# First attention of a two-block kernel: inverse softmax sums spread through memory, values made for two query tiles at once

## What was changed

The diagonals, the product of ones and its copy go. VectorE writes the inverse sums of two tiles next to each other; the DMA queue of SyncE stores them in a buffer in memory and loads them back, each head's 256 numbers broadcast over 64 partitions. The transposed exponentials of two tiles lie side by side in one buffer per head, and the value products of both tiles are made together behind the second tile, 256 columns wide where both tiles have the key block. The products go through banks 6 and 7 by turns, and VectorE scales 256 columns in one instruction. The lists of steps change with this: both groups of transposes come first, then the scores, then the values.

```diff
@@
-            ("negc", [ATT_H, S]), ("xs", [P, ST, D]), ("gates", [P, KT, S]), ("memkv", [2, P, 1024]))}
+            ("negc", [ATT_H, S]), ("xs", [P, ST, D]), ("gates", [P, KT, S]), ("memkv", [2, P, 1024]), ("inverse", [2 * ST, 2, P, 2]))}
@@
-        self.pt = [k.at(at, HALF) for at in pt]
-        self.on, self.diag = (k.at(on, 2, P), None) if diff else (None, k.at(on, 2, 2, P))
+        if diff:
+            self.pt, self.on = [k.at(at, HALF) for at in pt], k.at(on, 2, P)
+        else:
+            self.pt, self.spread = [k.at(at, ST, 2, P) for at in pt], [k.at(at, 2 * P) for at in on]
@@
-        "pe": "V0:0 R:-1 C:2 V1:0 V2:0",
-        "dve": "N:0 V0:0 M0:2 V1:0 M1:2 A:-1",
-        "act": "X0:1 V0:0 R:-1 D:0 V1:0 X1:1",
+        "pe": "T0:0 T1:0 C:2 W:0",
+        "dve": "N:0 T0:0 M0:2 T1:0 M1:2 A:-2",
+        "act": "X0:1 T0:0 T1:0 X1:1",
         "pool": "C:2",
-        "sp": "C:2",
+        "sp": "C:2 R:0",
@@
-        kinds = {"C": (Scores,), "M0": (Biased, (0,)), "M1": (Biased, (1,)), "X0": (Exponentials, (0,)), "X1": (Exponentials, (1,)), "N": (Normalise,),
-                 "V0": (Values, 0), "V1": (Values, 1), "V2": (Values, 2), "D": (Diagonals,), "R": (Spread,), "A": (ScaleAcross,)}
+        kinds = {"C": (Scores,), "M0": (Biased, (0,)), "M1": (Biased, (1,)), "X0": (Exponentials, (0,)), "X1": (Exponentials, (1,)), "N": (Inverted,),
+                 "T0": (TurnedAcross, 0), "T1": (TurnedAcross, 1), "W": (ValuesAcross,), "R": (SpreadRows,), "A": (ScaleAcross,)}
@@
-                    if not 0 <= at <= last or name == "V2" and len(self.groups(*divmod(at, ST))) < 3:
+                    if not 0 <= at <= last or name == "T1" and at % ST < 4 or name in "WRA" and at % 2 == 0:
@@
-class Diagonals(AttentionStep):
...
-class Spread(AttentionStep):
...
+class TurnedAcross(AttentionStep):
+    def __init__(self, k, of, i, iq, n):
+        super().__init__(k, of, i, iq)
+        self.groups = of.groups(i, iq)[2 * n:2 * n + 2]
...
+    def place(self, g, h, first, m):
+        return self.of.pt[h][:, first:first + m, self.iq % 2, :], self.k.ps[:, 4 + g % 2, 0:m * P].rearrange("p (a b) -> p a b", a=m)
+
+    def free(self, engine):
+        of = self.of
+        if was := of.before(self.i, self.iq, 1 + self.iq % 2):
+            engine.wait_ge(*self.s.valued.at((of.id, *was)))
...
+class Inverted(AcrossStep):
+    def dve(self, dve):
+        s, of, i, iq = self.s, self.of, self.i, self.iq
         for h in range(2):
+            dve.wait_ge(*s.exped.at((of.id, i, iq, h)))
+            dve.reciprocal(self.inverse[:, h, iq % 2:iq % 2 + 1], of.stat(iq, h)[:, 2:3]).then_inc(*s.inverted.up((of.id, i, iq, h)))
+
+class SpreadRows(AcrossStep):
+    def sp(self, sp):
+        s, of, n = self.s, self.of, self.n
+        rows = self.k.scratch["inverse"][n]
+        sp.wait_ge(*s.inverted.at((of.id, self.i, self.iq, 1)))
+        sp.dma_start(rows.rearrange("h p c -> p h c"), self.inverse).then_inc(*s.dma_inverse.up(n, 16))
+        if n > 1:
+            sp.wait_ge(*s.scaled_out.at((of.id, n - 2)))
+        sp.wait_ge(*s.dma_inverse.at(n))
+        for h in range(2):
+            sp.dma_start(self.spread[64 * h:64 * h + 64], rows[h].rearrange("p c -> (p c)").partition_broadcast(64)).then_inc(*s.dma_across.up((n, h), 16))
+
+class ValuesAcross(AcrossStep):
+    def pe(self, pe):
+        k, s, of, i, iq, b = self.k, self.s, self.of, self.i, self.iq, self.bank
+        k.bank_free(pe, b)
+        for g, _, first, _ in of.groups(i, iq - 1) + of.groups(i, iq):
+            pe.wait_ge(*s[of.copied(g)].at((of.id, g)))
+        heads = [(h, slice(64 * h, 64 * h + 64)) for h in range(2)]
+        both = lambda j, h, o, **at: pe.matmul(k.ps[o, b, 0:2 * P], of.v(i, j)[:, o], of.pt[h][:, j, :, :].rearrange("p a b -> p (a b)"), **at)
+        one = lambda j, c, h, o, **at: pe.matmul(k.ps[o, b, c * P:(c + 1) * P], of.v(i, j)[:, o], of.pt[h][:, j, c, :], **at)
...
+            for j in (*range(iq - 1), iq, iq - 1):
+                for h, o in heads:
+                    ins = one(j, 1, h, o, start=False, stop=False) if j == iq else both(j, h, o, start=(j == 0), stop=(j == iq - 1))
+        ins.then_inc(*s.valued.up((of.id, i, iq)))
+        k.free[b] = ("scaled_out", (of.id, self.n))
+
+class ScaleAcross(AcrossStep):
+    def dve(self, dve):
+        k, s, of, n, iq = self.k, self.s, self.of, self.n, self.iq
+        dve.wait_ge(*s.valued.at((of.id, self.i, iq)))
+        dve.wait_ge(*s.dma_across.at((n, 1)))
+        across = lambda a, names: a.rearrange(f"p ({names}) -> p a b", a=2)
+        dve.tensor_tensor(across(of.out(self.i)[:, (iq - 1) * P:(iq + 1) * P], "a b"), across(k.ps[:, self.bank, 0:2 * P], "a b"),
+                          across(self.spread, "b a"), ALU.mult).then_inc(*s.scaled_out.up((of.id, n)))
```

More of the change, by code:

```diff
@@ L1888, in pe @@
         if self.valued:
-            (self.values if of.diff else self.values_across)(pe)
+            self.values(pe)
     def values(self, pe):
@@ L1902, in values @@
         k.free[b] = ("scaled_out", (of.id, i, iq))
[L1904 to L1919, removed]
     def act(self, act):
@@ L1985 @@
-class Spread(AttentionStep):
+class TurnedAcross(AttentionStep):
+    def __init__(self, k, of, i, iq, n):
+        super().__init__(k, of, i, iq)
+        self.groups = of.groups(i, iq)[2 * n:2 * n + 2]
     def pe(self, pe):
         k, s, of, i, iq = self.k, self.s, self.of, self.i, self.iq
-        b = of.out_bank(iq)
-        pe.wait_ge(*s.diagonal.at((of.id, i, iq)))
-        for h in range(2):
[L1993 to L2001, removed]
@@ L2004 @@
-class ScaleAcross(AttentionStep):
-    def dve(self, dve):
[L2006 to L2009, removed]
+        for g, h, first, m in self.groups:
+            if first == 0:
+                pe.wait_ge(*s.exped.at((of.id, i, iq, h)))
+            k.bank_free(pe, 4 + g % 2)
+            for j in range(m):
+                ins = pe.transpose(k.ps[:, 4 + g % 2, j * P:(j + 1) * P], of.sc[:, of.buf(iq, h), (first + j) * P:(first + j + 1) * P], k.ident)
+            ins.then_inc(*s.turned_p.up((of.id, g)))
+            k.free[4 + g % 2] = (of.copied(g), (of.id, g))
@@ new lines, in place, with act @@
+    def place(self, g, h, first, m):
[4 more added lines that the diff above has]
+            engine.wait_ge(*self.s.valued.at((of.id, *was)))
+    def act(self, act):
+        s, of = self.s, self.of
+        for g, h, first, m in self.groups:
+            if of.copied(g) == "pt_act":
+                act.wait_ge(*s.turned_p.at((of.id, g)))
+                self.free(act)
+                act.copy(*self.place(g, h, first, m)).then_inc(*s.pt_act.up((of.id, g)))
@@ new lines, in dve, with __init__ @@
+    def dve(self, dve):
+        s, of = self.s, self.of
+        for g, h, first, m in self.groups:
+            if of.copied(g) == "pt_dve":
+                dve.wait_ge(*s.turned_p.at((of.id, g)))
+                self.free(dve)
+                dve.tensor_copy(*self.place(g, h, first, m)).then_inc(*s.pt_dve.up((of.id, g)))
+class AcrossStep(AttentionStep):
+    def __init__(self, k, of, i, iq):
+        super().__init__(k, of, i, iq)
+        self.n = (i * ST + iq) // 2
+        self.bank, self.spread = 6 + self.n % 2, of.spread[self.n % 2]
+        self.inverse = k.tok[:, 3].rearrange("p a b -> p (a b)")[:, 4 * self.n:4 * self.n + 4].rearrange("p (h c) -> p h c", h=2)
@@ new lines @@
+class ValuesAcross(AcrossStep):
[7 more added lines that the diff above has]
+        one = lambda j, c, h, o, **at: pe.matmul(k.ps[o, b, c * P:(c + 1) * P], of.v(i, j)[:, o], of.pt[h][:, j, c, :], **at)
+        if iq == 1:
+            for h, o in heads:
+                one(0, 0, h, o, start=True, stop=True)
+                one(0, 1, h, o, start=True, stop=False)
+                ins = one(1, 1, h, o, start=False, stop=True)
+        else:
+            for j in (*range(iq - 1), iq, iq - 1):
+                for h, o in heads:
+                    ins = one(j, 1, h, o, start=False, stop=False) if j == iq else both(j, h, o, start=(j == 0), stop=(j == iq - 1))
+        ins.then_inc(*s.valued.up((of.id, i, iq)))
+        k.free[b] = ("scaled_out", (of.id, self.n))
@@ L3073, in mixer @@
     of_qk = lambda i: [("copied_dve" if h else "copied_act", of[5 + 4 * j + i, h].id) for j in range(2) for h in range(2)]
-    att = Attention(k, 4, lambda i: q[:, i, :], lambda i: key[:, i, :], lambda i, j: v[:, j, toks[i]], lambda i, iq: mix[i][:, toks[iq]],
-                    k.XH, (k.XH + 4096, k.XH + 4608, F + 16912, F + 17424), k.XH + 5120, lambda iq: (iq + 1) * P, bias, ready=lambda i, iq: of_v + of_qk(i))
+    att = Attention(k, 4, lambda i: q[:, i, :], lambda i: key[:, i, :], lambda i, j: v[:, j, toks[i]], lambda i: mix[i],
+                    k.XH, (k.XL, k.XL + 2048), (k.XH + 4096, k.XH + 4352), lambda iq: (iq + 1) * P, bias, ready=lambda i, iq: of_v + of_qk(i))
     mem_turned = [("turn", st.id) for st in mem]
```

## The computation

```python
def forgetting_attention(q, k, v, log_f):
    ...
    c = jnp.cumsum(log_f, axis=1).transpose(0, 2, 1)
    ...
    def one_block(args):
        q_i, c_i, s0 = args
        scores = jnp.einsum('bqhd,bkhd->bhqk', q_i, k).astype(jnp.float32) * scale
        scores = scores + c_i[:, :, :, None] - c[:, :, None, :]
        qpos = s0 + jnp.arange(Q_BLOCK, dtype=jnp.int32)
        causal = kpos[None, :] <= qpos[:, None]
        scores = jnp.where(causal, scores, -jnp.inf)
        probs = jax.nn.softmax(scores, axis=-1).astype(v.dtype)
        return jnp.einsum('bhqk,bkhd->bqhd', probs, v)
```

## Where the time went without the edit

| what | value |
|---|---|
| median of 3 runs | 2948.33 us (2946.57 to 2954.94) |
| profiled execution | 2949.01 us, span 2947.8 us |
| first to last value product (L1916) | 228.5 to 363.8 us |
| 280 to 300 us: busy PE, DVE, ACT, POOL | 18.01, 12.44, 13.32, 3.67 us of 20 |
| 320 to 340 us: busy PE, DVE, ACT, POOL | 18.96, 13.83, 14.84, 6.51 us of 20 |
| granted TensorE clock, 240 to 372 us | 1.00 |

### One profiled run, no edit

One profiled execution on the slowest core, in us unless ns is written; L12 is line 12 of the kernel. 1 busy time (PEld: TensorE's weight loads), 2 busy tenths in 40 slices (PEclk: granted clock), 3 DMA queues, 4 the chain that ended last, 5 costly groups with the idle time before them and its releaser, 6 DMA issues.

```text
span 2947.8 us, 49845 instructions
## 1 busy us (share of the span) xinstructions
PE 2735.0 (93%) x20906; PEld 2196.4 (75%) x20906; DVE 1402.7 (48%) x2610; ACT 951.3 (32%) x1915; POOL 570.4 (19%) x531
## 2 busy tenths in 40 slices
PE   8999989999999999999999988888879999999869
PEld 6785667888888887778888855787757878767647
DVE  4336674333333333443455306777554333377753
ACT  3226743211111111243121122444453122255551
POOL 1003253111111111225111102222113202122111
PEclk9999989999999999999999996999989999999989
DMA  3121031121111111112111210010023201101032
GB/s 122 47 72 37 24 128 58 36 72 50 44 50 51 43 51 43 51 57 86 57 30 44 72 48 2 4 32 4 4 93 114 79 15 53 33 33 33 33 115 114
DMA packets 152607, 157.18 MB, mean 53 GB/s; under 512 B 4928, under 2 KB 124346, under 8 KB 150850
## 3 DMA queue, kind: packets, MB, share of 16 engines
q1 hardware_dynamic: 152386, 153.99, 16.2%
HBM read 131.92 MB, written 22.05 MB: 52 GB/s over the span
## 4 chain that ended last, share of the span: by engine, by line
PE 82%; DVE 6%; ACT 4%; issue 3%; POOL 3%; DMA 2%; DVEq 0%; SPq 0%; ACTq 0%; POOLq 0%
PE ps L932 14%; PE ps L934 13%; PE ps L933 13%; PE ps L2403 7%; PE ps L987 5%; PE ps L989 5%; PE ps L988 5%; PE ps L1808 3%; PE ps L1885 2%; PE ps L1553 2%; PE ps L1555 2%; PE ps L1554 2%; PE ps L1899 1%; DMA sb<-in_w_ffn_gate 1%; PE ps L1916 1%
## 5 line engine op out<-in xcount | busy, mean ns | idle before, releaser
L932 PE MATMUL ps<-r,r 128*128 128x512 f32 (+1 forms) x1760 | 698.7, 397 | 2.7 <-DVE r L897 1.9
L934 PE MATMUL ps<-r,r 128*128 128x512 f32 (+1 forms) x1760 | 684.4, 389 | 0.0
L933 PE MATMUL ps<-r,r 128*128 128x512 f32 (+1 forms) x1760 | 683.9, 389 | 0.0
L878 POOL TENSOR_TENSOR sb<-sb 128x1024 f32<-128x1024 f32 x117 | 230.3, 1978 | 1226.1 <-DMA sb<-in_w_ffn_up 484.5
L932 PEld LDWEIGHTS ps<-r,r 128*128 128x128 f32 x1760 | 332.5, 189 | 94.2 <-issue 20.9
L897 DVE TENSOR_TENSOR r<-sb,r 128x1024 fp32r<-128x1024 f32 x182 | 236.4, 1315 | 311.6 <-ACT r L892 311.4
L934 PEld LDWEIGHTS ps<-r,r 128*128 128x128 f32 x1760 | 331.9, 189 | 69.0
L933 PEld LDWEIGHTS ps<-r,r 128*128 128x128 f32 x1760 | 332.6, 189 | 65.6 <-issue 1.8
L987 PE MATMUL ps<-r,r 128*128 128x512 f32 (+1 forms) x768 | 304.0, 396 | 53.0 <-ACT r L1475 28.8
L2403 PE MATMUL ps<-sb 64*64 64x64 f16 (+2 forms) x8832 | 271.4, 216 | 34.2 <-issue 13.7
L2403 PEld LDWEIGHTS ps<-sb 64*64 64x64 f32 (+1 forms) x8832 | 254.8, 126 | 58.8 <-issue 39.7
(11 more groups left out here) (263 smaller groups left out, 3415.1 us busy)
## 6 DMA issues: line engine op xcount, KB each, us to landing
sb<-in_a_w_in SPq DMA_DIRECT2D x29, 512.0 KB, 4.0
sb<-in_w_out SPq DMA_DIRECT2D x24, 512.0 KB, 6.5
sb<-in_w_ffn_gate SPq DMA_DIRECT2D x22, 512.0 KB, 4.5
sb<-in_w_ffn_up SPq DMA_DIRECT2D x22, 512.0 KB, 3.9
sb<-in_w_ffn_down SPq DMA_DIRECT2D x22, 512.0 KB, 3.5
sb<-in_w_in SPq DMA_DIRECT2D x17, 512.0 KB, 4.3
xs<-sb SPq DMA_DIRECT2D x4, 2048.0 KB, 6.9
gates<-sb SPq DMA_DIRECT2D x32, 256.0 KB, 2.0
```

The source lines that it names most:

```text
L878: pool.tensor_tensor(w.raw, w.raw, w.gain.unsqueeze(2).broadcast_to((P, w.nk, w.n)), ALU.mult).then_inc(*s.w_gain.up(w.id))
L932: pe.matmul(self.out, w.hi[:, q, self.cols], hi, start=(q == 0), stop=False)
L933: pe.matmul(self.out, w.hi[:, q, self.cols], lo, start=False, stop=False)
L934: ins = pe.matmul(self.out, w.lo[:, q, self.cols], hi, start=False, stop=(q == w.nk - 1))
```

## A guess before measuring

No engine was taken as full: the stage is a ring of hand-overs between TensorE, VectorE and ScalarE, so TensorE's idle time counts. 8 us more idle less 3.0 us removed, over four pairs, adds 20 us: 2967 us, range 2952 to 2981.

## Measured

The kernel now needs 0.74% more time.

The changed kernel takes 2970.82 us (median of 5 runs, 2966.11 to 2979.37), against 2948.33 us: ratio 1.0074, 95% interval 1.0058 to 1.0089. It is slower, by some 22 us.

What follows compares the result with a forecast made beforehand.

Steps and rivals of the forecast that it cites:

- Removed: In each of 32 tiles, two ones-by-diagonal products go: 0.37 us of TensorE, 3.0 us a head pair, 11.8 us in all.
- Not gained: In the value products, 256 columns at once should cost twice 128 (sixteen value records take 0.88 us); no saving.
- Added: Adjacent transposes and late block of values: TensorE idle 10 us in tiles 4 to 7 against 2 us, net 5 us a pair.
- the walk: Stepping through one head pair with traced durations; it gave the 10 us of TensorE idle, and 33 us a pair before.
- The trip through memory stays hidden: The inverse sums' store and reload has at least half a tile pair to spare and should cost no time.
- The other side: Transposes' waits hide behind waits VectorE causes anyway, so 11.8 us come through: 2936 us; chance of faster 0.08.
- The forecast sum (20 us): Over four head pairs: 8 us more TensorE idle less 3.0 us removed, 5 us a pair, 20 us in all.

## Afterwards

### Why the prediction was right, and the steps that missed

The forecast was 2967 us, slower, because TensorE would stand idle more than it is relieved of; 2970.82 us was measured, and the mechanism held in the main. The main cause of the loss is the new order of TensorE's list. Both groups of transposes stand together and ahead of the next scores, so TensorE waits for the copies between them and VectorE waits for the scores; and the values wait as one block for VectorE's last copy, which is behind the bias add of those scores. In one head pair TensorE's waits rose from 1.5 to 9.5 us, and the pair from 33.8 to 38.8 us.

Each part was priced by a run; ratios are to the kernel before on the same chip. The changed kernel stands at 1.0074. With the scores put back between the transposes it was 1.0040, and an undisturbed head pair (full clock all through) fell from 38.8 to 36.1 us. With, besides, the values of each tile made by themselves, still behind all copies, it was 1.0030 and 36.1 us: no difference to be told. With the values of the first four key blocks waiting only for their own copies it was 1.0013 and 34.5 us; the last two intervals overlap, so this step rests on the pairs. With, besides, the load of the next pair's bias rows ahead of the transfers of the inverse sums it was 0.9974 and 32.1 us. The other way round, the kernel before with only the place of transposes and scores changed took 1.0045 and 37.4 us a pair, against 33.8 us. And with the transfers left out and the new order kept it was 1.0080, so the trip through memory isn't the cause.

Point by point:

- *Removed: 3.0 us of TensorE a head pair, as the products of ones go.* Right in kind. With the old order and prompt bias rows a head pair took 32.1 us against 33.8 us, so 1.7 us of the 3.0 us came through in the sum of all that the change alters there. No run separates what ScalarE's relief is worth.
- *Not gained: 256 columns cost twice 128.* Nearly. Sixteen weight loads took 1.52 us over 256 columns and 0.88 us over 128, 0.24 us less than twice. Made per tile, 128 wide, the values left the ratio where it was (1.0075 against 1.0074), with a pair 0.5 us longer; with the scores put back, both widths gave 36.1 us.
- *Added: TensorE idle 10 us in a pair against 2 us, net 5 us.* Right in size: the waits sum to 9.5 and 1.5 us, and the undisturbed pair went from 33.8 to 38.8 us. The division inside it was off. Scores put back between the transposes were worth 2.7 us a pair (3.2 us where the values were made per tile), where the same walk gave 4.2. The place of transposes and scores alone, in the kernel before, cost 3.6 us a pair, where the walk gave 5 to 6. The walk allowed some 0.3 us to hear of a copy; in the changed kernel's trace a weight load that waited for a copy of VectorE starts 0.05 to 0.12 us after its end. So that term was too long; what else was mis-sized is open.
- *The trip through memory stays hidden.* This step missed, though little of the 22 us hangs on it. The transfers were in time for all scalings but the last, where VectorE waited 4.3 us, all but some 1 us of it beside the last values. But their waits stand in SyncE's list ahead of the load of the next pair's bias rows, which was issued 1.2 us after the pair's first wide bias add, where it used to be issued 7.6 us ahead of it. It went out 1.1 us behind the loads of the inverse sums, which had stood 3.1 us for their store to land. By the Trainium skill, page "DMA: Bandwidth & Descriptors", section "Anatomy of one DMA", a semaphore is waited for on the issuing sequencer and never by the DMA engines. The trace agrees. With only this load put ahead in the changed kernel, the pair was 0.8 us shorter and the ratio 1.0067 against 1.0074, no clear difference. With the old order back, the late rows cost VectorE 2.7 to 4.1 us at each of three borders of head pairs and raised the ratio from 0.9974 to 1.0013.
- *Not foreseen: TensorE's clock.* In the changed kernel TensorE was busy for 0.20 us of one 2 us stretch (290 to 292 us), and in the next the granted clock was 0.57; for some 3 us it was at the lower of its two levels. By the Trainium skill, page "TensorE: Matmul & The Clock Gate", part 1, the clock is halved unless activity holds it up. The trace agrees. That pair took 39.7 us, 0.8 us more than the undisturbed one, and the same happened again in the last pair (0.50 in 372 to 374 us). In the second and third pairs of the variants, those in which the clock fell were 1.0 to 5.9 us longer than the undisturbed one of the same run; some of that may be other waits. The changed kernel with only the scores put back spread over 2957 to 2975 us, and its slowest run had the lowest mean granted clock (0.964). The term was missing from the sum. It is no part of the main cause, for the kernel before with the new place of transposes and scores kept full clock in all head pairs and was still 1.0045.
- *The other side, 2936 us, if only the removals count.* The best that was reached by this way of spreading, once two lists were put in order and the values made per tile, is 8 us below the kernel before (2943.60 against 2951.44 us on the same chip), of 11.8 us thought possible.

The forecast sum (20 us) and the measured loss (22 us) agree partly by luck. Of the 21.0 us by which the stage's last scaling came later, 14.2 us lie in the three full periods, 1.2 us ahead of them and 5.5 us in the end of the last pair. There a block of values ran at half clock, the last values are one block of 3 us, and the scaling waits some 1 us more for its transfer. 2.7 us came back behind the stage (the span is 18.3 us longer), most of it soon: a load of weights issued at 414.79 us before is issued at 433.23 us after, 18.4 us later. What gave it back is open.

### What to carry to other kernels

When an exchange saves work on an engine that isn't full, check first what its list of steps then holds between a hand-over and its return. Here the early values were also the filler under a bias add and a copy. The products of ones (0.37 us a tile) may have been a filler too; no run tested that by itself. A store and a reload in an issuing engine's list delayed the load written behind them by some 9 us here, so put the loads that others need first. To find the cost of an order, put the order alone into the old kernel, and undo it alone in the new one; the two needn't add up: here they gave 3.6 and 2.7 us a pair.

### What the runs showed of the hardware

TensorE's granted clock fell in the middle of a stage in which it was busy three quarters of the time (29.3 of 38.8 us in an undisturbed pair). The changed kernel, in stretches of 2 us (the stretch, its length, busy time and count of PE, PEld, DVE, ACT and POOL, granted clock, DMA share, GB/s):

```profile
288.00:290.00 2.00, 1.86 (x8) 0.55 (x8) 0.11 (x1) 0.89 (x2) 0.00 (x0) 1.00 0.08 8
290.00:292.00 2.00, 0.20 (x2) 0.23 (x4) 1.97 (x5) 0.66 (x1) 0.00 (x0) 1.00 0.00 0
292.00:294.00 2.00, 2.00 (x13) 1.42 (x11) 1.43 (x6) 0.58 (x2) 0.00 (x0) 0.57 0.87 303
294.00:296.00 2.00, 2.00 (x14) 1.27 (x10) 0.00 (x0) 0.00 (x0) 0.00 (x0) 0.58 0.70 287
296.00:298.00 2.00, 1.76 (x14) 1.27 (x13) 0.69 (x1) 0.66 (x2) 1.25 (x4) 1.00 0.00 0
```

TensorE does 0.20 us of work between 290 and 292 us, waiting for VectorE; then the block of values runs at the level of 1.2 instead of 2.4 GHz, and its first sixteen loads take longer:

```profile
291.77 2.46 PEld L2044 LDWEIGHTS ps<-sb 128*64 128x64 f32 x16 [2.75 <-issue]
```

It is the same instruction group that took 1.52 us one pair later, behind the same 2.75 us gap, at full clock. Another pair later it was slow again:

```profile
370.27 2.46 PEld L2044 LDWEIGHTS ps<-sb 128*64 128x64 f32 x16 [2.75 <-issue]
```

So the wait is paid a second time, in some pairs and not in others. A small transfer took 3 us: the store of a tile pair's 512 inverse sums (2 KB, 8 bytes to a row) 3.2 us and each broadcast load 2.9 us to land (medians).
